# The gate projections of three head groups as Strassen's seven products, in a stage ahead of the groups

### What does this kernel compute?

```python
# SEQ = 512, D_MODEL = 1024, CHUNK = 64, D_FF = 2816, GLA_HEADS = 4, HGRN_HEADS = 8
def rmsnorm(x, w):
    x32 = x.astype(jnp.float32)
    return x32 * lax.rsqrt(jnp.mean(x32 * x32, axis=-1, keepdims=True) + EPS) * w.astype(jnp.float32)

def chunk_gated_linear_attn(q, k, v, log_g, scale):
    """Causal gated linear attention with per-key-channel decay, chunkwise form.
    S_t = diag(exp(log_g_t)) S_{t-1} + k_t^T v_t ;  o_t = (scale q_t) S_t.
    q, k, log_g: (B, T, H, dk); v: (B, T, H, dv) -> (B, T, H, dv) float32."""
    B, T, H, dk = q.shape
    dv = v.shape[-1]
    N = T // CHUNK

    def blk(t):
        return t.astype(jnp.float32).reshape(B, N, CHUNK, H, t.shape[-1]).transpose(0, 3, 1, 2, 4)

    q, k, v, log_g = blk(q) * scale, blk(k), blk(v), blk(log_g)
    b = jnp.cumsum(log_g, axis=3)
    b_ref = b[..., CHUNK // 2 - 1:CHUNK // 2, :]
    b_last = b[..., -1:, :]
    causal = jnp.tril(jnp.ones((CHUNK, CHUNK), dtype=bool))
    scores = jnp.einsum('bhnik,bhnjk->bhnij', q * jnp.exp(b - b_ref), k * jnp.exp(b_ref - b))
    scores = jnp.where(causal, scores, 0.0)
    o_intra = jnp.einsum('bhnij,bhnjv->bhniv', scores, v)
    chunk_state = jnp.einsum('bhnjk,bhnjv->bhnkv', k * jnp.exp(b_last - b), v)
    chunk_decay = jnp.exp(b_last[..., 0, :])

    def step(S, inp):
        d, u = inp
        return d[..., None] * S + u, S

    _, S_prev = lax.scan(step, jnp.zeros((B, H, dk, dv), jnp.float32),
                         (jnp.moveaxis(chunk_decay, 2, 0), jnp.moveaxis(chunk_state, 2, 0)))
    S_prev = jnp.moveaxis(S_prev, 0, 2)
    o_inter = jnp.einsum('bhnik,bhnkv->bhniv', q * jnp.exp(b), S_prev)
    return (o_intra + o_inter).transpose(0, 2, 3, 1, 4).reshape(B, T, H, dv)

def token_mixer(h, w_in, w_gk2, b_gk2, gla_norm_w, lb, hgrn_norm_w, w_out):
    B, T, _ = h.shape
    proj = h @ w_in
    idx = np.cumsum(np.array(IN_SIZES))[:-1].tolist()
    gq, gk, gv, gg, glr, hq, hf, hi, hg, ma, mb = jnp.split(proj, idx, axis=-1)

    def heads(t, n):
        return t.reshape(B, T, n, t.shape[-1] // n)

    log_alpha = jax.nn.log_sigmoid((glr @ w_gk2 + b_gk2).astype(jnp.float32)) / GLA_LOGIT_NORM
    o_a = chunk_gated_linear_attn(heads(gq, GLA_HEADS), heads(gk, GLA_HEADS), heads(gv, GLA_HEADS),
                                  heads(log_alpha, GLA_HEADS), GLA_DK ** -0.5)
    y_a = (rmsnorm(o_a, gla_norm_w) * jax.nn.silu(heads(gg, GLA_HEADS))).reshape(B, T, GLA_V)

    sf = jax.nn.sigmoid(hf.astype(jnp.float32))
    f = lb + (1.0 - lb) * sf
    key = (1.0 - lb) * jax.nn.sigmoid(-hf.astype(jnp.float32))
    o_b = chunk_gated_linear_attn(heads(jax.nn.silu(hq), HGRN_HEADS), heads(key, HGRN_HEADS),
                                  heads(hi, HGRN_HEADS), heads(jnp.log(f), HGRN_HEADS), HGRN_EXPAND ** -0.5)
    y_b = (rmsnorm(o_b, hgrn_norm_w) * jax.nn.silu(heads(hg, HGRN_HEADS))).reshape(B, T, HGRN_V)

    merged = jax.nn.sigmoid(ma) * y_a + jax.nn.sigmoid(mb) * y_b
    return merged @ w_out

def conv_ffn(h, w_up, conv_w, conv_b, w_down):
    u = h @ w_up
    u = lax.conv_general_dilated(u, conv_w[:, None, :].astype(u.dtype), window_strides=(1,),
                                 padding=[(CONV_W - 1, 0)],
                                 dimension_numbers=('NWC', 'WIO', 'NWC'),
                                 feature_group_count=2 * D_FF) + conv_b
    gate, up = jnp.split(u, 2, axis=-1)
    return (jax.nn.silu(gate) * up) @ w_down
...
    lb_all = jnp.cumsum(jax.nn.softmax(hgrn_lb.astype(jnp.float32), axis=0), axis=0)
    c_act = jax.nn.silu(c.astype(jnp.float32))
    h_res = x
    for l in range(DEPTH):
        ada = c_act @ w_ada[l] + b_ada[l]
        sh_a, sc_a, g_a, sh_f, sc_f, g_f = [t[:, None, :] for t in jnp.split(ada, 6, axis=-1)]
        h = rmsnorm(h_res, norm_mix_w[l]) * (1.0 + sc_a) + sh_a
        h_res = h_res + g_a * token_mixer(h, w_in[l], w_gk2[l], b_gk2[l], gla_norm_w[l],
                                          lb_all[l], hgrn_norm_w[l], w_out[l])
        h = rmsnorm(h_res, norm_ffn_w[l]) * (1.0 + sc_f) + sh_f
        h_res = h_res + g_f * conv_ffn(h, w_up[l], conv_w[l], conv_b[l], w_down[l])
    return rmsnorm(h_res, final_norm_w).astype(out_dtype)
```

### Which lines change?

Units 8 to 11 and 14 to 17 (the output and merge gates) of groups 0, 1 and 2 leave the groups. They are six products of 512 tokens x 1024 by 1024 x 512 columns. Two at a time they form one product by 1024 x 1024 blocks, which is made by Strassen's method: seven products of 256 x 512 by 512 x 512 in place of eight. This stage stands between the value tiles of the start and group 0, and has 21 block products of two units of 12 matmuls each. GpSimd makes the four sums of the left side once (`left_full`); the sums of weight blocks are made by VectorE (`g_sum`) and by loads that add to the tile (`add_block`). ScalarE copies three partial products of each pair out of PSUM (`stash_product`), VectorE folds them with later ones (`g_fold`), and the finished gates wait in the tensors `merged` and `gate`. The rows of the adaLN weights, formerly summed on VectorE in all of groups 0 to 3, are spread over the shorter groups.

Group 0 has six units left (0, 1, 6, 7, 12, 13), groups 1 and 2 have ten (0 to 7, 12, 13), group 3 keeps its 18. The HGRN2 heads of groups 0 to 2 are finished between the first units of the next group. The loops over groups are written out.

```diff
+QUADS = [("A", 0), ("A", 1), ("A", 2), ("B", 0), ("B", 1), ("B", 2)]
+PAIRS = len(QUADS) // 2
+G11, GS1, GS2, GS4, GS3, G21, GA22 = range(7)
+G_PASSES = ([(0, p) for p in (G11, G21, GS1, GS2, GS4, GS3)] + [(1, G11), (0, GA22)]
+            + [(1, p) for p in (GS1, GS2, GS4, GS3, G21, GA22)]
+            + [(2, p) for p in (G11, GS1, GS2, GS4, GS3, G21, GA22)])
+G_UNITS = [(q, p, i) for q, p in G_PASSES for i in range(2)]
+NG = len(G_UNITS)
+G_TILES = [(q, p, b) for q, p in G_PASSES if p in (GS4, GS3, G21, GA22) for b in range(2)]
+NT = len(G_TILES)
...
+RUNS = ((0, 1, 6, 7, 12, 13), tuple(range(8)) + (12, 13), tuple(range(8)) + (12, 13), tuple(range(NU)))
+EXEC = [(g, n) for g in range(GROUPS) for n in RUNS[g]]
+SPLIT_AT = ({1: ((0, 6),), 6: ((0, 7), (1, 2)), 7: ((0, 12), (1, 3)), 12: ((0, 13), (1, 4)), 13: ((1, 0), (1, 1))},
+            {0: ((1, 5),), 1: ((1, 6),), 2: ((1, 7),), 6: ((2, 2),), 7: ((1, 12), (2, 3)), 12: ((1, 13), (2, 4)),
+             13: ((2, 0), (2, 1))},
+            {0: ((2, 5),), 1: ((2, 6),), 2: ((2, 7),), 6: ((3, 2),), 7: ((2, 12), (3, 3)), 12: ((2, 13), (3, 4)),
+             13: ((3, 0), (3, 1))},
+            {0: ((3, 5),), 1: ((3, 6),), 2: ((3, 7),), 6: ((3, 8), (3, 9), (3, 10)), 7: ((3, 11),), 8: ((3, 12),),
+             9: ((3, 13),), 12: ((3, 14), (3, 15), (3, 16)), 13: ((3, 17),), 14: ((4, 0),), 15: ((4, 1),)})
+SPLITS = [(0, 0), (0, 1)] + [m for g in range(GROUPS) for n in RUNS[g] for m in SPLIT_AT[g].get(n, ())]
+FIRST = PIECES + NG
...
+            pool.wait_ge(lr_done, 1)
+            pool.tensor_tensor(left_full(0), left_full(3), left_full(0), ALU.subtract).then_inc(a_made, 1)
+            pool.wait_ge(a_made, 1)
+            pool.tensor_tensor(left_full(1), left_full(0), left_full(1), ALU.add).then_inc(a_made, 1)
+            pool.wait_ge(a_made, 2)
+            pool.tensor_tensor(left_full(2), left_full(1), left_full(2), ALU.subtract).then_inc(a_made, 1)
+            pool.tensor_tensor(left_full(3), left_full(1), left_full(3), ALU.subtract).then_inc(a_made, 1)
+            for j in range(NG):
+                if j - RING in G_END and G_END[j - RING][1] in (GS4, GS3, G21, GA22):
+                    g_gates(*G_END[j - RING])
+                if j + 2 < NG and G_UNITS[j + 2][1] == GS1:
+                    q, p, i = G_UNITS[j + 2]
+                    pool.wait_ge(t_made, 4 * q + i + 1)
+                    add_block(q, 2, i, block_at(q, 1, i), t_added[i])
+                q, p, i = G_UNITS[j]
+                if p == GS2:
+                    pool.wait_ge(lo_made, PIECES + j + 1)
+                    add_block(q, 3, i, block_at(q, 0, i), t_added[2 + i])
...
+            def block_hi(j):
+
+                q, p, i = G_UNITS[j]
+                if p in G_SUMS:
+                    act.wait_ge(t_made, 4 * q + 2 * (p == GS2) + i + 1)
+                elif p in (GS3, GA22):
+                    act.wait_ge(t_added[i if p == GS3 else 2 + i], g_added(q))
+                else:
+                    act.wait_ge(*block_count(q, G_BLOCK[p], i))
+                if j < 2:
+                    pass
+                elif j < RING:
+                    act.wait_ge(proj_done, PIECES)
+                else:
+                    act.wait_ge(proj_done, PIECES + j - RING + 1)
+                act.activation(wide_w(w_hi, j), flat(block_at(q, G_BLOCK[p], i)), ACT.Copy).then_inc(hi_made, 1)
...
+            def stash_product(q, p):
+
+                at = G_STASHED.index(p)
+                act.wait_ge(proj_done, PIECES + g_end(q, p) + 1)
+                act.wait_ge(p_lo_made, (2, 2, 4)[at])
...
+                for b in range(2):
+                    act.activation(stash[:, at, b], ps[:, g_banks(q, p)[b]], ACT.Copy).then_inc(stashed, 1)
...
+                    splits = SPLIT_AT[g].get(n, ())
+                    if n == S_HQ and not last:
+                        split_hi_g(*splits[0])
+                        splits = splits[1:]
...
+                    if n == 10 and last or n == S_HQ + 1 and not last:
+                        if not last:
+                            split_hi_g(*SPLIT_AT[g][n][0])
+                        exps(g, 1, 1.0)
+                    if n == 11 and last or n == S_HQ + 1 and not last:
+                        exps(g, 2, 1.0)
+                        if not last:
+                            split_hi_g(*SPLIT_AT[g][n][1])
+                    if g == 0 and n == 6:
                         exps(g, 0, 1.0 / LOGIT_NORM)
...
+                    evacuate(g, n)
+                    if g == 0 and n == 0:
+                        softplus(g)
...
+            def g_fold(q, p):
+
+                at, bank = (G21, GS3, GS4).index(p), g_banks(q, p)
+                dve.wait_ge(proj_done, PIECES + g_end(q, p) + 1)
+                dve.wait_ge(stashed, g_stash(q, G_STASHED[at]) + 2)
+                for b in range(2):
+                    if p == G21:
+                        ins = dve.tensor_tensor(stash[:, at, b], ps[:, bank[b]], stash[:, at, b], ALU.add)
+                    else:
+                        ins = dve.scalar_tensor_tensor(out=stash[:, at, b], in0=stash[:, at, b], scalar=-1.0, in1=ps[:, bank[b]],
+                                                       op0=ALU.mult, op1=ALU.subtract)
+                    ins.then_inc(folded, 1)
...
+            def g_sum(j):
+
+                q, p, i = G_UNITS[j]
+                a, b = G_SUMS[p]
...
+                dve.tensor_tensor(flat(block_at(q, a, i)), flat(block_at(q, a, i)), flat(block_at(q, b, i)), ALU.add
+                                  ).then_inc(t_made, 1)
...
+                    if g == 0 and n == 0:
+                        gla_z(0)
+                        next_gk2(1)
+                    if g == 0 and n == 1:
+                        gla_decays(0)
...
+                    if late:
+                        split_lo_g(*SPLIT_AT[g][n][0])
+                        if g == 0:
+                            states(g, 0)
...
                         decays(g, 2, 0)
-                    if n == 11:
                         times_k(g, 1)
                         times_k(g, 2)
-                    if n == 14:
+                        split_lo_g(*SPLIT_AT[g][n][1])
+                    else:
+                        for m in SPLIT_AT[g].get(n, ()):
+                            split_lo_g(*m)
...
+                sl, more = g_slot(j), p not in (G11, GS1, G21)
+                for c in range(2):
+                    k = 2 * i + c
+                    b_hi, b_lo = (w[:, sl, 4 * c:4 * c + 4] for w in (w_hi, w_lo))
+                    for b in range(2):
+                        bank = ps[:, g_banks(q, p)[b]].rearrange("p (a b) -> p a b", b=P)
+                        if p in (G11, G21, GA22):
+                            kk, tok = k + 4 * (p != G11), slice((b + 2 * (p == GA22)) * P, (b + 1 + 2 * (p == GA22)) * P)
+                            a_hi, a_lo = h_hi[:, kk, tok], h_lo[:, kk, tok]
+                        else:
+                            a = (GS1, GS2, GS4, GS3).index(p)
+                            a_hi, a_lo = comb_hi[:, a, k, b * P:(b + 1) * P], comb_lo[:, a, k, b * P:(b + 1) * P]
+                        pe.matmul(bank, a_hi, b_hi, start=not more and k == 0, stop=False, skip_group_check=more)
+                        pe.matmul(bank, a_hi, b_lo, start=False, stop=False, skip_group_check=more)
+                        last = pe.matmul(bank, a_lo, b_hi, start=False, stop=k == 3, skip_group_check=more)
+                last.then_inc(proj_done, 1)
...
+            def group(g):
+                p, last = g - 1, g == GROUPS - 1
+                for n in RUNS[g]:
+                    product(g, n)
+                    if g and n == 0:
                         pe.wait_ge(z_made, g + 1)
+                        turn(p, 1)
+                        pe.wait_ge(sT_made, p * 3 + 1)
+                        turn(p, 2)
+                    if g and n == 1:
+                        tile_states(p, (1, 2))
+                        pe.wait_ge(kT_made, p * 3 + 3)
+                        score(p, 1)
+                        score(p, 2)
+                    if g and n == 2:
+                        outputs(p, (1, 2))
...
+                    if n == S_HQ + 1 and not last:
+                        low_rank(g + 1)
...
+            for j in range(NG):
+                block_product(j)
+            low_rank(0)
+            for g in range(GROUPS):
+                group(g)
```

More of the change, by code:

```diff
@@ L141, in raw_slot @@
 def raw_slot(u):
-    return (u - AHEAD) % RAW
+    return (u - FIRST) % RAW
 def raw_count(u):
[L147 to L173, removed]
@@ new lines, in exec_of, with split_of, quad_of, w_slot @@
+def exec_of(g, n):
+    return FIRST + EXEC.index((g, n))
+def split_of(g, n):
+    return FIRST + SPLITS.index((g, n))
+def quad_of(n):
+    for q in (2, S_A, S_B):
+        if q <= n < q + 4:
+            return q
+    return None
+def w_slot(g, n):
+    if g == GROUPS:
+        return n
+    q = quad_of(n)
+    return n % 2 if q is None else 2 + n - q
```

(90 more changed lines are left out.)

771 lines of the change are left out of this document (511 added, 260 removed).

### What did one profiled run look like?

How to read it: one execution, slowest core, us unless ns; L and a number is a source line. 1 busy time by engine, 2 the same in 40 slices (tenths; PEclk the granted TensorE clock), 3 DMA queues, 4 the chain that set the end, 5 groups by cost and what they waited for, 6 DMA issues and landing times.

```text
span 887.2 us, 13356 instructions
## 1 busy us (share of the span) xinstructions
PE 871.8 (98%) x4760; PEld 723.2 (82%) x4760; DVE 542.4 (61%) x723; ACT 477.3 (54%) x716; POOL 211.0 (24%) x203
## 2 busy tenths in 40 slices
PE   7999999999999999999999999999999999999997
PEld 6778888888888888888888887888888888888885
DVE  3558864557644577445765547744444444599995
ACT  4586645566555665566666544633333333366574
POOL 2112253202531024311254000211111111434200
PEclk9999999999999999999999999999999999999999
DMA  9957253471534724256234932333333336499912
GB/s 337 377 160 222 82 172 97 124 200 36 130 108 119 196 63 118 89 148 189 71 95 142 154 109 71 108 107 95 95 95 95 95 95 227 112 267 206 240 39 96
DMA packets 154600, 123.73 MB, mean 139 GB/s; under 512 B 3976, under 2 KB 137442, under 8 KB 154305
## 3 DMA queue, kind: packets, MB, share of 16 engines
q1 hardware_dynamic: 147952, 110.84, 42.4%
q0 software_dynamic: 6608, 12.40, 7.6%
HBM read 119.02 MB, written 4.20 MB: 139 GB/s over the span
## 4 chain that ended last, share of the span: by engine, by line
PE 91%; issue 3%; DVE 2%; ACT 2%; POOL 1%; DMA 1%; POOLq 0%; DVEq 0%; ACTq 0%
PE ps L1703 22%; PE ps L1704 22%; PE ps L1705 22%; PE ps L2062 4%; PE ps L2063 4%; PE ps L2064 4%; PE ps L1784 2%; PE ps L1868 1%; PE ps L1957 1%; PE ps L1958 1%; PE ps L1961 1%; PE ps L1870 1%; PE ps L1850 1%; PE ps L1728 1%; PE ps L1720 1%
## 5 line engine op out<-in xcount | busy, mean ns | idle before, releaser
L1703 PE MATMUL ps<-h_hi,w_hi 128*128 128x512 f32 (+1 forms) x568 | 220.4, 388 | 0.0
L1705 PE MATMUL ps<-h_hi,w_lo 128*128 128x512 f32 (+1 forms) x568 | 219.3, 386 | 0.0
L1704 PE MATMUL ps<-h_lo,w_hi 128*128 128x512 f32 (+1 forms) x568 | 219.2, 386 | 0.0
L1141 DVE TENSOR_TENSOR w_lo<-raw,w_hi 128x1024 fp32r<-128x1024 f32 x122 | 159.5, 1321 | 76.2 <-ACT w_hi L746 75.9
L1703 PE MATMUL ps<-w_hi,h_hi 128*128 128x512 f32 x352 | 140.4, 399 | 0.2 <-DVE w_lo L1141 0.2
L746 ACT ACTIVATE w_hi<-raw 128x1024 fp32r<-128x1024 f32 x122 | 125.9, 1051 | 26.7 <-DMA raw<-in_w_in_dram 18.5
L1705 PE MATMUL ps<-w_hi,h_lo 128*128 128x512 f32 x352 | 137.1, 390 | 0.0
L1704 PE MATMUL ps<-w_lo,h_hi 128*128 128x512 f32 x352 | 137.1, 389 | 0.0
L1703 PEld LDWEIGHTS ps<-h_hi,w_hi 128*128 128x128 f32 x568 | 106.7, 188 | 21.7 <-issue 0.2
L1705 PEld LDWEIGHTS ps<-h_hi,w_lo 128*128 128x128 f32 x568 | 106.6, 188 | 21.7
L1704 PEld LDWEIGHTS ps<-h_lo,w_hi 128*128 128x128 f32 x568 | 106.7, 188 | 21.5 <-issue 0.2
(11 more groups left out here) (260 smaller groups left out, 1286.6 us busy)
## 6 DMA issues: line engine op xcount, KB each, us to landing
raw<-in_w_in_dram SPq DMA_DIRECT2D x68, 512.0 KB, 4.5
raw<-in_w_up_dram SPq DMA_DIRECT2D x44, 512.0 KB, 3.8
ada_w<-in_w_ada_dram SPq DMA_DIRECT2D x32, 512.0 KB, 4.3
ada_w<-in_w_ada_dram SPq DMA_DIRECT2D x8, 1024.0 KB, 9.3
hres<-in_w_down_dram POOLq DMA_DIRECT2D x12, 512.0 KB, 9.6
raw<-in_w_down_dram SPq DMA_DIRECT2D x11, 512.0 KB, 5.9
raw<-in_w_out_dram SPq DMA_DIRECT2D x8, 512.0 KB, 7.5
x_tok<-in_x_dram SPq DMA_DIRECT2D x4, 512.0 KB, 8.6
```

The costliest lines, as they stand in the source:

```text
L1141: dve.tensor_tensor(w_lo[:, slot(u)].rearrange("p k c -> p (k c)"), raw[:, raw_slot(u)].rearrange("p k c -> p (k c)"), w_hi[:, slot(u)].re ...
L1703: pe.matmul(dst, a_hi, b_hi, start=start and i == 0, stop=False)
L1704: pe.matmul(dst, a_hi, b_lo, start=False, stop=False)
L1705: last = pe.matmul(dst, a_lo, b_hi, start=False, stop=stop and i == n - 1)
```

### How fast was the old version?

| | before |
|---|---|
| time, median of 3 runs | 887.88 us (887.08 to 889.05) |
| time of the profiled execution | 888.9 us |
| its span in the trace | 887.2 us |
| TensorE (PE) busy | 871.8 us (98%) |
| VectorE (DVE) busy | 542.4 us (61%) |
| ScalarE (ACT) busy | 477.3 us (54%) |
| GpSimd (POOL) busy | 211.0 us (24%) |
| TensorE's share of the chain that ended last | 91% |
| DMA | 123.73 MB, mean 139 GB/s |

### What happened to the run time?

Run time went up by 1.8%.

The changed kernel took 904.09 us, median of 4 runs (901.76 to 906.95), against 888.32 us (887.08 to 889.05) for the kernel before on the same chip: 1.018 times as long, 95% interval 1.0144 to 1.0217. It is 15.8 us slower. The profiled execution took 906.95 us, with a span of 905.2 us (887.2 before).

What follows compares the result with a forecast made beforehand. The prediction took TensorE to bound the kernel where the change acts, so time follows the number of matmuls. Its sum was 887.9 - 16.3 + 3 + 3 + 4 = 881.6 us; it predicted 881 us, 80% range 872 to 892 us.

Steps and rivals of the forecast that it cites:

- The gain, 72 matmuls at 0.227 us, 16.3 us: New stage: 504 matmuls in block products replace 576 in six gate products, removing 72, or 16.3 us, all on the path.
- I expect VectorE to keep up, except for 3 us: New stage: VectorE, about 100 us of work in 115 us of TensorE's, loses 3 us at left sums or adding loads.
- 3 us lost in group 0: Group 0: the split of unit 6 ends at 13.9 us, but TensorE wants unit 6 at 10.9 us.
- 4 us at the seams: Three seams: HGRN2 decays and exponentials stand only three units ahead of their transposes, not four; 1.3 us each, 4 us in all.
- The worst case: VectorE waits in turn; TensorE stalls about 1 us at most of 21 products, 3 us per seam: about 893 us; slower 0.20.

### Why was the prediction wrong?

It said 881 us (872 to 892) and gave "slower" a chance of 0.20; the kernel took 904.1 us against 888.3 us. Its sum took 16.3 us off for the removed matmuls and put 10 us on for waits: 3 us in the new stage, 3 us in group 0 and 4 us at the three seams between groups. The trace has 12.5, 9.4 and 8.7 us there, waits and low clock together. The main cause of the loss is that TensorE had to wait for VectorE and for those that VectorE holds up, 24.0 us in nine waits and one of 0.2 us where the kernel before had 0.4 us, and ran at 1.2 GHz behind four of them, which cost 6.9 us more. With these waits taken down to 3.7 us the kernel took 878.1 us, 9.4 us less than the kernel before. That kernel has every matmul of the changed one, but leaves out most of the left sums and gate multiplications on GpSimd and of the weight sums and key products on VectorE, so it shows the cause and is no repair.

- **The gain, 72 matmuls at 0.227 us, 16.3 us: right.** The 878.1 us bear it out to about a microsecond. Only the 288 matmuls with summed left sides stood 0.2325 us apart, 1.6 us in all; the runs do not say why, and with GpSimd's sums and multiplications in the stage cut to a few columns it stayed so.
- **"I expect VectorE to keep up, except for 3 us": this step failed.** The stage lost 9.3 us in waits and 3.2 us by the clock. The estimate took each split at the kernel's mean of 1.32 us. Beside GpSimd's four left sums VectorE's operations took 2.6 to 3.4 us in place of 1.21 us, right where the ring of weight slots was being filled and there was no lead. With the left sums alone left out, 6.0 of the 9.3 us of waits went, and the kernel took 897.8 us, 6.3 us less. The other 3.3 us stayed when the gate multiplications on GpSimd were cut too and VectorE's load was down from 110.6 to 89.7 us in 131 us. Of these, 2.4 us were a wait for ScalarE's copy of the third product. ScalarE came to it at 76.3 us, as it had stood still until 67.2 us for VectorE, which was busy without a pause from 55.4 us on, with four weight sums among its work. With the weight sums cut to a few columns the copy came 4.4 us sooner and the wait was gone. Whether another order of the two queues would do the same was not tried. The last 0.9 us, for a fold, stayed in every run. The load as a share of the stage, 87% in the estimate and 84% in the trace, told neither; the first 13 us of the stage did.
- **"3 us lost in group 0": right mechanism, too small.** The wait for the split of unit 6 was 6.2 us, and the clock behind it cost 1.9 us. The estimate let the softplus of the first head start when unit 0 was done, and took 7.8 us from there to the end of the split. In fact it waited 1.85 us more for its input z, in front of which VectorE sat 6.95 us in a wait for GpSimd to clear `sT`, and the chain took 9.1 us, as ScalarE had to load its function table once more, 1.28 us. With the two splits put ahead of the head's work in the queues, and the z ahead of that wait, group 0's waits fell from 7.5 to 2.6 us, and the kernel took 898.2 us. The low clock did not go with them: another stretch of 3.4 us came behind a 2.0 us wait.
- **"4 us at the seams": too small, and the wait was for something else.** The seams cost 7.0 us of waits and 1.7 us of clock. The wait was laid to the transposes' inputs, but those were ready: at the second seam the key product `kp` of the last head was finished at 309.2 us, before TensorE was done with its unit at 309.7 us. TensorE waited until 312.3 us for the next group's z, which stood at the end of VectorE's queue. That z is not an input of the transposes; its product lies in the PSUM bank that they write. Moving it forward let only 2.0 of the 7.0 us go, as the next things in the queue (a split and the product that frees a bank) were then late by 1.3 to 1.9 us. With the z moved and the products `kp` and `ks` cut to a few columns as well, the seams' waits went altogether: VectorE's work at the seams was the cause, and its order only chose which wait showed it.
- **The clock: not in the sum at all.** It stood at 1.00 in all windows around the groups of the kernel before, and I left it there. Behind waits of 3.5, 2.2, 6.2 and 2.6 us TensorE ran at 1.2 GHz, for 13.8 us in all; behind five others, one of 2.7 and one of 2.6 us among them, it did not. The Trainium skill, page "TensorE: Matmul & The Clock Gate", section "HAM oscillation — how this bites in real kernels", describes a kernel in which waits for data throttle the clock, so that the work behind each wait starts at half speed. The trace agrees for four of the nine waits: matmuls stood 0.43 us apart behind the first one, for instance.
- **The worst case named was 893 us.** It put a microsecond of wait on most of the 21 block products and 3 us on each seam, about 21 us over the 871.6 us that the matmuls alone would leave. The waits came to 23.6 us, so the sum was nearly right there, though the 7.5 us in group 0 were not among them. What the worst case lacked is above all the low clock, 6.9 us, and the wider spacing, 1.6 us.

With the z moved forward, the order of group 0 changed, and the left sums and gate multiplications on GpSimd cut to a few columns, all at once, the kernel took 888.4 us, 1.0006 times the time before (0.9996 to 1.0015). The single gains were 1.7, 5.9 and 7.7 us. They add up to that within half a microsecond, which is partly luck, as the times of the changed kernel spread over 5.2 us. Only the first two edits keep the result right, and the two alone were not timed together; their single gains leave an estimated 904.1 - 1.7 - 5.9 = 896.5 us. So no kernel here that computes the right result is faster than the one before.

### What carries over to other kernels?

When work is taken from an engine that is busy all the time, what is taken is also cover: list for each short chain on the other engines how many units of the busy engine stood over it before and how many stand after, and follow the queues in order, with everything that stands ahead of the one that is waited for, bank releases too. Take durations of VectorE's two-input operations from a stretch with GpSimd working beside them if the change puts it there. Follow the first microseconds of a new stage operation by operation, as nothing has been made ahead there. Give the low clock a term of its own in the sum: here four of the six new waits over 2 us were followed by it, at 1.7 us of lost work each on average. And count the function tables that ScalarE must load when a stage with another function is put in front of a chain.

### What did the runs show of the hardware?

- VectorE's two-input operations of 1.21 us took up to 3.42 us beside GpSimd's, and GpSimd's own slowed too: the left sums went from 2.4 to 3.3 us, and a 256-column multiplication from 0.74 to as much as 2.4 us.
- The low clock did not go by the length of a wait alone: two waits of 2.60 us ended at 312 and at 386 us, at the second and third seam, and only the first was followed by a stretch at 1.2 GHz. A wait of 2.19 us was followed by one, too. In the wait of 6.16 us, from 194.4 to 200.6 us, the clock fell at 197.6 us, before the wait was over.
- Matmuls of the same shape stood 0.2325 us apart when their left side came from the summed tiles and 0.227 to 0.229 us when it came from `h_hi` and `h_lo`, with all of GpSimd's work or with its sums and multiplications cut. The cause stays open.
